# Residual block with mixer and experts: x transposed ahead of its norm, first projection's weights in two halves

### What is the reference?

```python
def rms_norm(x, g):
    xf = x.astype(jnp.float32)
    y = xf * lax.rsqrt(jnp.mean(xf * xf, axis=-1, keepdims=True) + NORM_EPS)
    return (y * g.astype(jnp.float32)).astype(x.dtype)
...
def token_mixer(h, positions, w_in, b_fgate, ...):
    proj = h @ w_in                      # 1024 x 4008
    q_f, k_f, v_f, f_logit, q_lat, kv_lat, gate_logit = jnp.split(proj, ...)
    ...                                  # forgetting attention, latent attention
    gates = jax.nn.sigmoid(gate_logit.reshape(B, S, N_BRANCHES, D_MODEL) + b_merge)
    merged = gates[:, :, 0] * (y_fox @ w_fox_out) + gates[:, :, 1] * (y_mla @ w_mla_out)
    return merged @ w_o
...
def reference(x, positions, g_attn_norm, w_in, ...):
    for l in range(DEPTH):               # DEPTH 1, x is 1 x 256 x 1024 f32
        h = rms_norm(x, g_attn_norm[l])
        x = x + token_mixer(h, ...)
        h = rms_norm(x, g_ffn_norm[l])
        x = x + moe_ffn(h, ...)          # top 4 of 32 experts, each 1024 -> 2 x 1024 -> 1024
    return rms_norm(x, g_final)
```

### What does the change do?

The raw x is transposed as soon as it lands. 1/rms becomes a diagonal matrix, which TensorE multiplies by ones so that bank 6 holds 1/rms of each token along the columns. hT now holds x times the gain without the norm, and the small projection reads that; its result is scaled by 1/rms when it leaves PSUM. The normed h, needed by the large projections, is formed from hT and bank 6 in a second array, h_T, which lies where the scaled x lay. The weights of the small projection come as two transfers of four row blocks each, issued right behind x without a wait, and three small loads move from ScalarE's queue to SyncE's behind them. A Sqrt on one element is put ahead of the squares on ScalarE. The splits of h run in two halves. The counts of the semaphores that this shifts are adjusted in lines not shown.

```diff
@@ -59,7 +59,7 @@
-USES = ([(f"xT{i}", i) for i in range(4)] + [("vecT", 7)] + [("small0", 4), ("small1", 5)]
+USES = ([(f"xT{i}", i) for i in range(4)] + [("vecT", 7), ("rT", 6)] + [("small0", 4), ("small1", 5)]
         + [(f"qk{i}", 6 + i % 2) for i in range(8)] + [("v0", 0), ("v1", 1)]
...
@@ -221,6 +221,9 @@
+    h_T = hn[:, :, :].rearrange("p t d -> p (t d)").rearrange("p (k s) -> p k s", k=KT)
+    diag = small[:, 768:1024].rearrange("p (t s) -> p t s", t=TT)
+
     def fz(i):
...
@@ -400,14 +407,19 @@
-        sp.wait_ge(x_here[0], 16)
-
         def load(c, pairs):
             for dst, src in pairs:
                 sp.dma_start(dst, src).then_inc(slot_in[c % PRE_RING], 16)
         qkv = w_q_b[0].rearrange("(k p) n -> p k n", p=P)
-        pre = [[(wsm, w_in_v[:, :, COL_SMALL:COL_GATE])]]
+        for half, here in ((0, small_here), (1, slot_in[C_SMALL])):
+            ks = slice(4 * half, 4 * half + 4)
+            sp.dma_start(wsm[:, ks, :], w_in_v[:, ks, COL_SMALL:COL_GATE]).then_inc(here, 16)
+        sp.dma_start(bf[:, :], b_fgate[0:1, :].to_broadcast([P, HEADS])).then_inc(misc_here, 16)
+        for t in range(TT):
+            sp.dma_start(pos_i[:, t:t + 1], pos_in[0, t * P:t * P + P].rearrange("(p a) -> p a", a=1))\
+              .then_inc(misc_here, 16)
+        pre = [[]]
         pre += [[(cols(C_Q + i), w_in_v[:, :, 512 * i:512 * i + 512])] for i in range(3)]
...
@@ -563,10 +575,8 @@
         act.dma_start(vec[27:35, :], g_ffn[0].rearrange("(k p) -> k p", p=P)).then_inc(vec_here, 16)
-        act.dma_start(bf[:, :], b_fgate[0:1, :].to_broadcast([P, HEADS])).then_inc(vec_here, 16)
-        for t in range(TT):
-            act.dma_start(pos_i[:, t:t + 1], pos_in[0, t * P:t * P + P].rearrange("(p a) -> p a", a=1))\
-               .then_inc(vec_here, 16)
+        act.wait_ge(consts, 3)
+        nc.scalar.activation(tiny[:, 56:57], ones[:, 0:1], ACT.Sqrt).then_inc(act_step, 1)
...
@@ -576,7 +586,8 @@
             act.wait_ge(x_here[t], 16)
-            nc.scalar.activation(hn[:, t, :], x[:, t, :], ACT.Square, accum_out=tiny[:, t:t + 1]).then_inc(sq_x, 1)
+            nc.scalar.activation(h_T[:, 4 * t:4 * t + 4, :].rearrange("p k s -> p (k s)"), x[:, t, :], ACT.Square,
+                                 accum_out=tiny[:, t:t + 1]).then_inc(sq_x, 1)
         root_of_mean(0, 0)
...
@@ -605,9 +616,9 @@
-        for i in range(4):
-            was_read(act, f"xT{i}")
-        nc.scalar.activation(hs[0][:, :, :], hT[:, :, :], ACT.Copy).then_inc(h_hi, 1)
+        for i in range(2):
+            act.wait_ge(h_ready, i + 1)
+            nc.scalar.activation(hs[0][:, 4 * i:4 * i + 4, :], h_T[:, 4 * i:4 * i + 4, :], ACT.Copy).then_inc(h_hi, 1)
         split_hi(0)
...
@@ -792,12 +803,13 @@
+        dve.wait_ge(consts, 2)
         for t in range(TT):
             mean_square(t, t)
         for t in range(TT):
             rsqrt(t, t)
-            nc.vector.tensor_scalar(hn[:, t, :], x[:, t, :], tiny[:, 6 + t:7 + t], None, ALU.mult)\
-              .then_inc(xn_ready, 1)
+            nc.vector.tensor_scalar(diag[:, t, :], ident[:, :], tiny[:, 6 + t:7 + t], None, ALU.mult)\
+              .then_inc(diag_ready, 1)
         bank_full(dve, "vecT")
...
@@ -809,6 +821,16 @@
+        bank_full(dve, "rT")
+        for i in range(2):
+            for j in (2 * i, 2 * i + 1):
+                was_read(dve, f"xT{j}")
+            ins = nc.vector.tensor_tensor(h_T[:, 4 * i:4 * i + 4, :], hT[:, 4 * i:4 * i + 4, :],
+                                          bank[6][:, None, 0:SEQ].to_broadcast([P, 4, SEQ]), ALU.mult)
+            ins.then_inc(h_ready, 1)
+        dve.wait_ge(h_ready, 2)
+        dve.sem_inc(read[6], 1)
+
         def rest(out, whole, hi):
...
@@ -828,13 +850,15 @@
-        dve.wait_ge(h_hi, 1)
-        rest(hs[1][:, :, :], hT[:, :, :], hs[0][:, :, :]).then_inc(h_split, 1)
+        for i in range(2):
+            dve.wait_ge(h_hi, i + 1)
+            ks = slice(4 * i, 4 * i + 4)
+            rest(hs[1][:, ks, :], h_T[:, ks, :], hs[0][:, ks, :]).then_inc(h_split, 1)
         split_lo(0)
         split_lo(1)
-        dve.wait_ge(vec_here, 16 * 8)
+        dve.wait_ge(misc_here, 16 * 3)
         dve.wait_ge(consts, CONSTS)
...
@@ -859,7 +883,8 @@
             bank_full(dve, f"small{t}")
-            nc.vector.tensor_copy(spj[:, t, :], bank[4 + t][:, 0:N_SMALL]).then_inc(read[4 + t], 1)
+            nc.vector.tensor_scalar(spj[:, t, :], bank[4 + t][:, 0:N_SMALL], tiny[:, 6 + t:7 + t], None, ALU.mult)\
+              .then_inc(read[4 + t], 1)
         was_read(dve, "small0")
...
@@ -1211,32 +1236,35 @@
-        def to_features(prefix, banks, norm):
-
+        pe.wait_ge(consts, 2)
+        for t in range(TT):
+            pe.wait_ge(x_here[t], 16)
+            for i in range(4):
+                for k in (2 * i, 2 * i + 1):
+                    ins = nc.tensor.transpose(bank[i][:, (k % 2) * SEQ + t * P:(k % 2) * SEQ + t * P + P],
+                                              x[:, t, k * P:k * P + P], ident[:, :])
+                if t == TT - 1:
+                    filled(f"xT{i}", ins)
+        pe.wait_ge(vec_here, 16 * 5)
+        filled("vecT", nc.tensor.transpose(bank[7][:, 0:35], vec[0:35, :], ident[0:35, 0:35]))
+        pe.wait_ge(consts, 3)
+        pe.wait_ge(diag_ready, TT)
+        for t in range(TT):
+            ins = mm(bank[6][:, t * P:t * P + P], ones[:, :], diag[:, t, :])
+        filled("rT", ins)
+
+        for half in range(2):
+            if half:
+                chunk_here(pe, C_SMALL)
+            else:
+                pe.wait_ge(small_here, 16)
             for t in range(TT):
-                pe.wait_ge(xn_ready, norm * TT + t + 1)
-                for i in range(4):
-                    if t == 0:
-                        take_bank(pe, f"{prefix}{i}")
-                    for k in (2 * i, 2 * i + 1):
-                        ins = nc.tensor.transpose(bank[banks + i][:, (k % 2) * SEQ + t * P:(k % 2) * SEQ + t * P + P],
-                                                  hn[:, t, k * P:k * P + P], ident[:, :])
-                    if t == TT - 1:
-                        filled(f"{prefix}{i}", ins)
-
+                for k in range(4 * half, 4 * half + 4):
+                    was_read(pe, f"xT{k // 2}")
+                    ins = mm(bank[4 + t][:, 0:N_SMALL], hT[:, k, t * P:t * P + P], wsm[:, k, :], k == 0, k == KT - 1)
+                if half:
+                    filled(f"small{t}", ins)
         pe.wait_ge(consts, CONSTS_PE)
-        to_features("xT", 0, 0)
-        pe.wait_ge(vec_here, 16 * 8)
-        filled("vecT", nc.tensor.transpose(bank[7][:, 0:35], vec[0:35, :], ident[0:35, 0:35]))
-
-
-        for i in range(4):
-            was_read(pe, f"xT{i}")
-        chunk_here(pe, C_SMALL)
-        for t in range(TT):
-            for k in range(KT):
-                ins = mm(bank[4 + t][:, 0:N_SMALL], hT[:, k, t * P:t * P + P], wsm[:, k, :], k == 0, k == KT - 1)
-            filled(f"small{t}", ins)
         every = slice(None)
```

More of the change, by code:

```diff
@@ L240, in build @@
     vec_here = sem("vec_here")
+    small_here = sem("small_here")
+    misc_here = sem("misc_here")
+    diag_ready = sem("diag_ready")
+    h_ready = sem("h_ready")
     late_here = sem("late_here")
@@ L551, in _ @@
         pool.tensor_tensor(hn[:, 1, :], hn[:, 1, :], gbig, ALU.mult).then_inc(xn_ready, 1)
-        pool.wait_ge(xn_ready, 4)
+        pool.wait_ge(xn_ready, 2)
         pool.wait_ge(x_kept, 1)
@@ L1249, in columns @@
             return ins
-        pe.wait_ge(h_split, 1)
+        pe.wait_ge(h_split, 2)
         for i in range(8):
@@ L1473, in _ @@
         was_read(pe, "bgT")
-        pe.wait_ge(xn_ready, 4)
+        pe.wait_ge(xn_ready, 2)
         pe.wait_ge(most_ready, 1)
```

### What does the profiler show before the change?

The page is one execution under the profiler, slowest core; times in us unless marked ns, Lnnn a source line. Parts: engine busy times, 40 slices in busy tenths (PEclk is TensorE's granted clock), DMA queues, the critical chain, the costliest instruction groups (busy, mean ns, idle before and its releaser), DMA issues.

```text
span 1153.3 us, 13605 instructions
## 1 busy us (share of the span) xinstructions
PE 1051.5 (91%) x5365; PEld 511.7 (44%) x5365; DVE 274.8 (24%) x545; ACT 255.4 (22%) x444; POOL 29.4 (3%) x83
## 2 busy tenths in 40 slices
PE   5989999889999999999999999998898989898885
PEld 3967888644343434343434343343333333333332
DVE  4556777402111111111111112110101010111112
ACT  4544464311111111111111121112111211111113
POOL 3040000100000000000000000000000000000000
PEclk9999999989999999999999999999999999999998
DMA  9741448789999999999999999999999999999992
GB/s 333 250 145 74 146 149 309 316 330 415 428 427 430 428 427 428 428 429 428 428 429 429 427 428 429 428 428 430 428 429 427 428 428 429 428 430 427 429 427 123
DMA packets 40082, 432.86 MB, mean 375 GB/s; under 512 B 3939, under 2 KB 5014, under 8 KB 15446
## 3 DMA queue, kind: packets, MB, share of 16 engines
q1 hardware_dynamic: 39216, 431.40, 89.6%
q0 software_dynamic: 336, 1.07, 0.3%
q10 hardware_dynamic: 502, 0.02, 0.0%
HBM read 431.43 MB, written 1.05 MB: 375 GB/s over the span
## 4 chain that ended last, share of the span: by engine, by line
PE 67%; DMA 18%; DVE 6%; SPq 4%; issue 2%; ACT 2%; POOL 1%; another core or an unknown queue 0%; DVEq 0%; ACTq 0%; POOLq 0%
PE psum L1199 64%; DMA ring<-in_w_gu 17%; SPq L442 4%; PE psum L1546 2%; DVE w_lo L814 1%; DVE small L1149 1%; DVE small L1139 1%; DVE small L1150 1%; DVE small L1144 1%; DMA x<-in_b_down 1%; ACT small L737 1%; DVE small L1146 0%; PE psum L1536 0%; PE psum L1348 0%
## 5 line engine op out<-in xcount | busy, mean ns | idle before, releaser
L1199 PE MATMUL psum<-ring,x 128*64 128x512 f32 x1792 | 401.2, 595 | 26.0 <-DMA ring<-in_w_gu 24.7
L1199 PEld LDWEIGHTS psum<-ring,x 128*64 128x64 f32 x1792 | 124.9, 137 | 283.3 <-issue 233.8
L1199 PE MATMUL psum<-arena,small 128*64 128x512 f32 x768 | 171.0, 594 | 27.5 <-DVE small L1150 27.5
L1139 DVE TENSOR_TENSOR small<-psum,small 128x512 f32<-128x512 f32 x32 | 22.1, 692 | 586.7 <-PE psum L1546 586.7
L737 ACT ACTIVATE small<-psum 128x512 f32<-128x512 f32 x64 | 34.7, 595 | 384.1 <-PE psum L1199 384.1
L1199 PEld LDWEIGHTS psum<-arena,small 128*64 128x64 f32 x768 | 53.8, 137 | 141.3 <-issue 100.5
L748 ACT ACTIVATE x<-psum 64x512 f32<-64x512 f32 x64 | 37.8, 591 | 249.0 <-PE psum L1199 248.2
L1199 PE MATMUL psum<-small,hn 128*128 128x128 f32 x544 | 68.9, 287 | 4.1 <-DMA x<-in_b_down 4.1
L1199 PEld LDWEIGHTS psum<-small,hn 128*128 128x128 f32 x544 | 67.6, 202 | 4.4 <-DMA x<-in_b_down 4.4
L1199 PE MATMUL psum<-x,small 128*128 128x512 f32 x136 | 65.6, 606 | 1.3 <-ACT x L748 1.3
L814 DVE TENSOR_TENSOR w_lo<-ring,w_hi 128x512 fp32r<-128x512 f32 (+1 forms) x61 | 55.0, 921 | 18.9 <-ACT w_hi L605 18.9
(11 more groups left out here) (228 smaller groups left out, 813.5 us busy)
## 6 DMA issues: line engine op xcount, KB each, us to landing
ring<-in_w_gu SPq DMA_DIRECT2D x112, 2048.0 KB, 43.5
arena<-in_w_down SPq DMA_DIRECT2D x48, 2048.0 KB, 40.0
arena<-in_w_gu SPq DMA_DIRECT2D x16, 2048.0 KB, 41.9
ring<-in_w_down SPq DMA_DIRECT2D x16, 2048.0 KB, 37.5
ring<-in_w_in SPq DMA_DIRECT2D x7, 2048.0 KB, 13.4
ring<-in_w_o SPq DMA_DIRECT2D x2, 2048.0 KB, 7.8
ring<-in_w_fox_out SPq DMA_DIRECT2D x1, 2048.0 KB, 7.9
ring<-in_w_mla_out SPq DMA_DIRECT2D x1, 2048.0 KB, 7.8
```

Of the source, the lines that this page charges most:

```text
L1139: nc.vector.tensor_tensor(gt, turned_view[0], bias(0), ALU.add).then_inc(gate_read, 1)
L1199: return nc.tensor.matmul(o, lhsT, rhs, start=start, stop=stop, skip_group_check=True)
```

### What were the times without the change?

| what | value |
|---|---|
| median of 3 runs | 1155.63 us |
| profiled execution, its own time | 1155.03 us |
| its span | 1153.3 us |
| TensorE (PE) busy | 1051.5 us, 91% |
| VectorE (DVE) busy | 274.8 us, 24% |
| ScalarE (ACT) busy | 255.4 us, 22% |
| read from memory | 431.43 MB, 375 GB/s over the span |
| largest part of the chain that ended last | PE L1199, 64% |

### What happened to the run time?

Run time stayed within half a per cent, down by 0.28%.

The changed kernel takes 1154.72 us (median of 20 runs, 1151.47 to 1157.02). The kernel before, timed again beside it in 20 runs, takes 1158.16 us (1155.3 to 1160.56). The ratio is 0.9972, with a 95% interval of 0.9962 to 0.9982. By the ratio that is a gain of 3.2 us (2.1 to 4.4), where 5.9 us were forecast.

A forecast was written before the change was run, and what follows sets the result against it. Other engines' chain was taken to hold TensorE in the opening, TensorE itself to hold the end from the first projection on. The projection's 5.9 us earlier start, off 1155.6, gave 1149.7 us, range 1147.0 to 1152.8 us.

The forecast's parts named there:

- The head of the chain: Opening up to the first projection: with the norm out, transposes begin near 4.2 and the projection near 10.0, 5.9 us earlier.
- The length of the projection: First projection, 424 columns on TensorE: it lasts 13.3 us, with the added small work running beside it.
- The first of the next weights are ready before TensorE asks, near 23.4: Behind the projection: next weights, split from 17.97 on, need some 3 us more, so TensorE would not wait for them.
- Behind it TensorE is busy for 30.7 of 30.7 us, so the gain goes on: Stretch after the projection: TensorE has no idle time there, so the 5.9 us gain passes through whole.
- milder danger: Opening: table loads stay or x lands later beside the weights, leaving 3 us of gain; no chance of its own given.
- the named danger: First projection kept wholly at the low clock: about 9.9 us longer, time near 1159.6 us; slower by over 0.5% given 0.05.

### Why was the forecast right about the direction and wrong about the size?

The forecast was 1149.7 us, a gain of 5.9 us; the gain is 3.2 us (ratio 0.9972, 0.9962 to 0.9982). TensorE did come earlier to the q projection, as forecast. The main cause of the shortfall is that the landing of the first q weights, together with the fixed order of VectorE's and ScalarE's work behind it, then took over from TensorE as the limit. The landing is here the time at which ScalarE starts to split those weights, whose arrival it had waited for. With VectorE's order changed the kernel took 1151.51 us, with the landing made earlier 1151.38 us, and as it stands, beside them, 1153.93 us.

**The head of the chain: right.** The forecast let the transposes start near 4.2 and the projection near 10.0 instead of 15.94. The trace has 4.37 and 9.16, 6.8 us earlier. With Sqrt's table loaded first, no second table load was needed: the trace has one load of 1.28 us ahead of the squares and none behind them, where there had been another of 1.28 us at 7.59. The page "ScalarE activation tables: per-element evaluation and per-set limits" of the Trainium skill (section "What a function is on this engine") says that two functions of one set need no switch and that two of different sets are one load of 1283 ns apart; the trace agrees with 1.28 us for a load, and none between Sqrt and Square.

**The length of the projection: too long.** The forecast kept the 13.3 us of before. It took 11.62 us, at a granted clock of 1.00; before, 13.36 us at a mean of 0.87 came to the same 11.6 us of full clock. TensorE had been idle 0.65 us ahead of it, where it was 2.09 us before. That the shorter gap is the reason is not shown: behind a gap of 0.14 us the projection took 11.63 us in a second trace of the change, and 13.6 us in the two variants with the angles or the small loads moved. So TensorE was through at 20.78, and 8.5 us ahead of before (29.26).

**"The first of the next weights are ready before TensorE asks, near 23.4": wrong.** TensorE asked at 20.8, 2.6 us earlier than forecast, and the first q matmul could start only at 22.18: a wait of 1.40 us for the weights' low part, and 2.73 us in a second trace. That is 3.6 us behind the landing, where the forecast had some 3 us. The loads' issue was earlier in the program, but they landed at 18.59 and 20.24, not ahead of the 17.97 of before. The cause of the later landing is shown: three small loads (b_fgate and the positions) now sat on the same queue ahead of them, and the transfers fell to 159 GB/s for 3 us. With these three loads issued behind the q weights the hole moved behind them (393 GB/s in its old place), the weights landed at 16.37, and the kernel took 1151.38 us, ratio 0.9949 (0.9935 to 0.9963). The page "DMA: Bandwidth & Descriptors" of the Trainium skill, section "Queues, rings and completion order", says that SyncE and ScalarE each own one ring on each of the same 16 engines and that each engine consumes a ring in order; by that, loads in SyncE's rings stand in front of what follows there, and the moved hole agrees.

**"Behind it TensorE is busy for 30.7 of 30.7 us, so the gain goes on": wrong, and the larger miss.** The 30.7 us behind the projection were full because TensorE came to them late. Once it came early, it waited 3.18 us ahead of its third q tile, for the bank of the first. ScalarE reads this bank only after the squares of the latents; these wait for VectorE to evict the small projection; and that eviction, although the projection was done at 20.78, stood until 27.44 behind the split of the weights and the rotary angles. From the landing to the read of that bank it is 12.33 to 12.35 us in four traces with this order, wherever the landing is. The third q tile starts 12.8 us behind the landing where it waits for the bank; even with the landing of before, 17.97, that would be 30.7, some 4 us earlier than before, so 5.9 us could not pass here. (An estimate from these traces.) With the angles moved ahead of the split, into 4.9 us in which VectorE was idle, it is 9.14 us from the landing to the read; the wait for the bank vanishes from the trace, and the kernel takes 1151.51 us, ratio 0.9949 (0.9936 to 0.9962). Either move alone brings the gain to the size that was forecast: 0.0051 of 1157.20 us is 5.9 us (4.3 to 7.5). That the number is the same is chance, since TensorE had been 8.5 us ahead and not 5.9.

The forecast had named a milder danger that also leaves 3 us of gain, by table loads that stay or an x that lands later. The number fits, but neither happened: one table load went, and the transposes started at 4.37.

**The early weights in halves: worth nothing as they stand.** The forecast counted on them for a projection that starts near 10. They allow that, but with the weights in one transfer behind x, as before, and the small loads on ScalarE's queue, the kernel took 1153.79 us beside 1153.93 us of the whole change: the projection started 3.1 to 3.4 us later, and the read of the third q bank (35.87 beside 35.91 and 37.66) did not. It is the small loads ahead of the q weights that take the worth away: early weights with these loads behind the q weights gave the 1151.38 us.

**The clock: the named danger came in other places.** The forecast feared a whole projection at the low level, 9.9 us longer. In the changed kernel it ran at 1.00. In the variant with the weights in one transfer TensorE waited 3.08 us ahead of it, it began at 0.50 and took 14.61 us, 3.0 us more. In the changed kernel a low stretch came behind the new wait: 0.50 in 31.4 to 34.0 us. The sum of its first trace is then: 8.5 us ahead at the end of the projection, less 1.4 and 3.2 us of waits, leaves 3.9 us, and the third q bank is read 2.0 us earlier than before (35.91 against 37.92). Of the 1.9 us between, the low stretch takes some 1.4: from its first matmul to its read the third q tile took 4.56 us, where it took 3.17 and 3.18 us in the two variants without such a stretch.

Whether the low stretches further on add to the shortfall is open. Read at the same ScalarE instruction, the lead over the trace of before was, at 72 us, 2.0 and 0.3 us in two traces of the change, 5.6 us with the small loads moved and 6.0 us with the angles moved. At 259 us all four had lost 2.3 to 2.8 us of it, and the variant with the weights in one transfer 0.6 us. In between, the granted clock fell for some microseconds in every trace, that of before included (0.80 over 78 to 84 us there, 0.58 in the first trace of the change). But the traced execution of before lay 2.2 us under the median of its twenty, and the two of the change lay 1.6 and 3.6 us over theirs. So the traces show what held TensorE up, and what that costs in a typical execution stands on the medians; no run here held these stretches fixed.

### What carries over to other kernels?

A stage in which the main engine is busy throughout shows how it ran when that engine arrived last; before carrying a head start through it, ask of each of its inputs and of each of its buffers when they would be ready by themselves, and follow the in-order queues of the helping engines for that. Work that nobody waits for yet, like the rotary angles here, belongs in the idle time ahead of a landing and not behind it. Tiny loads can cost more by their place in the queue than by their size: here it paid to put them behind the large transfer that the chain waits for.

### What did the runs show of the hardware?

Three loads of at most 4 KB each, with 448 packets under 512 bytes in 8 to 13 us, brought the stream of weights from some 400 to 159 GB/s for 3 us, and the hole followed them when they were moved. The landing behind them was not steady: 18.59, 19.20 and 20.24 us in three traces in which the small loads stood ahead.

In two variants of the changed kernel (the rotary angles moved ahead of the weight split, the small loads moved behind the q weights) the projection took 13.6 us at a granted clock that the windows give as 1.00, where the changed kernel took 11.62; the first weight loads follow each other in 0.71 us, the later ones in 0.36. In the kernel before 0.71 us is the pace in the stretch that the windows give as 0.50 (17.5 to 20 us). What slowed them is not shown by these rows and stays open.
